# Latent attention in blocks of 1024 queries, with a ones product and transposes at the end of a block

## The diff under test

The latent stage gets a function of its own. It takes 24 blocks of 1024 queries; each of the 18 key tiles is one step, with the two halves of the queries in the two column halves of the value product. So no halves are to be added: two products with a 128x64 block of ones give the denominators in the layout of the values, VectorE takes reciprocals of 128x512 in two halves and multiplies, four transposes turn the result, and ScalarE copies it out. The ones product ("den") and the transposes ("turn") take places 18 and 27 in the round of the three score slots. The blocks are written out without loops.

```diff
--- before.py
+++ after.py
@@ -1341,6 +1341,321 @@
                 values(NKV - 1, n, n, 0)
                 folded(n - 1, n - 1)
                 folded(n, n)
+def latent_attention(nc, m, a, s, keep, kres, vres):
+    tag = "al_"
+    NP, HALVES = NT, 2
+    BLOCKS = LT * P // (HALVES * CH)
+    TOTAL = NQ * BLOCKS
+    W = HALVES * CH
+    QT = W // P
+    RING, C = 6, 3
+    spans = [(x, min(CH, T - x)) for x in range(0, T, CH)]
+    NS = len(spans)
+    NX = QT * NS
+    DEN_AT, TURN_AT, NSX = 18, 27, 3
+    AHEAD, EXTRA = (2,) * 16 + (0, 0), 2
+    ADD_D, ADD_P = (1, 3, 9, 10, 12), (5, 4, 6, 7, 8, 11, 13, 14, 15, 16, 17)
+    added_d = {j: i + 1 for i, j in enumerate(ADD_D)} | {0: 1}
+    added_p = {j: i + 1 for i, j in enumerate(ADD_P)} | {2: 1}
...
+    turn = [("max", x) for x in range(NX)]
+    turn.insert(DEN_AT, ("den", 0))
+    turn.insert(TURN_AT, ("turn", 0))
+    assert len(turn) % NSX == 0
+    groups = [[(kind, b if kind == "max" else b - 2, x, i % NSX) for i, (kind, x) in enumerate(turn)
+               if (b < TOTAL if kind == "max" else 0 <= b - 2 < TOTAL)] for b in range(TOTAL + 2)]
+    last_in, before = {}, {}
+    for group in groups:
+        for item in group:
+            before[item] = last_in.get(item[3])
+            last_in[item[3]] = item
...
+    st = [m.ps(tag + f"st{i}", (P, 2, CH)) for i in range(2)]
+    slots = [m.ps(tag + f"sx{i}") for i in range(NSX)]
+    acc = m.ps(tag + "acc")
...
+    head = lambda n: n // BLOCKS
+    group_of = lambda n: head(n) // QPK
+    tokens = lambda n: slice(CTX + n % BLOCKS * W, CTX + (n % BLOCKS + 1) * W)
+    ND, NPA = len(ADD_D), len(ADD_P)
+    def items(n):
+        at = 0
+        out = []
+        for j in range(NP):
+            extra = EXTRA if j and j % C == 0 else 0
+            out.append((range(at, at + extra), range(at + extra, at + extra + AHEAD[j])))
+            at += extra + AHEAD[j]
+        assert at == len(turn)
+        here = {turn.index((kind, x)): (kind, b, x, slot) for kind, b, x, slot in groups[n + 1]}
+        return [tuple([here[i] for i in r if i in here] for r in pair) for pair in out]
+    with nc.Block() as block:
+        @block.sync
+        def _(sp):
...
+            def row(n):
+                sp.wait_ge(negm_done, n + 1)
+                if n == 0:
+                    sp.wait_ge(zero_done, 1)
+                for i in range(QT):
+                    sp.dma_start(qb[HD:HD + 1, n % 2, i * P:(i + 1) * P].bitcast(F32), negm[:, n % 2, i:i + 1].bitcast(F32)).then_inc(row_ld[n % 2], 16)
...
+            for n in range(2):
+                load_x(n)
+                load(n)
+            row(0)
+            for n in range(TOTAL):
+                if n + 2 < TOTAL:
+                    sp.wait_ge(sx_mm, (n + 1) * NX)
+                    load_x(n + 2)
+                if n:
+                    store(n - 1)
+                if n + 1 < TOTAL:
+                    row(n + 1)
+                if n + 2 < TOTAL:
+                    sp.wait_ge(st_mm, (n + 1) * NP)
+                    load(n + 2)
...
+        @block.scalar
+        def _(act):
+            def weights(n, j):
+                k = n * NP + j
+                act.wait_ge(st_mm, k + 1)
+                if k >= RING:
+                    act.wait_ge(pv_mm, k - RING + 1)
+                    b, old = divmod(k - RING, NP)
+                    if old in added_d:
+                        act.wait_ge(add_d, b * ND + added_d[old])
+                    else:
+                        act.wait_ge(add_p, b * NPA + added_p[old])
+                nc.scalar.activation(e[:, k % RING], st[k % 2][:], ACT.Exp).then_inc(e_done, 1)
+            def out(n):
+                act.wait_ge(pv_mm, (n + 1) * NP)
+                if n >= 2:
+                    act.wait_ge(on_done, n - 1)
+                nc.scalar.activation(ot[:, n % 2, :], acc[:], ACT.Copy).then_inc(ot_done, 1)
+            def result(n, slot):
+                act.wait_ge(turn_mm, n + 1)
+                if n >= 2:
+                    act.wait_ge(stored[n % 2], 16 * HALVES * (n // 2))
+                nc.scalar.activation(o[:, n % 2].rearrange("p t b d -> p (t b d)"), slots[slot][:], ACT.Copy).then_inc(o_done, 1)
+            for n in range(TOTAL):
+                if n:
+                    out(n - 1)
+                for j in range(NP):
+                    weights(n, j)
+                    if j == 11 and n:
+                        result(n - 1, TURN_AT % NSX)
...
+        @block.gpsimd
+        def _(pool):
+            nc.gpsimd.memset(ones[:], 1.0).then_inc(ones_done, 1)
+            for n in range(TOTAL):
+                tile_e = lambda j: e[:, (n * NP + j) % RING]
+                for i, j in enumerate(ADD_P):
+                    pool.wait_ge(e_done, n * NP + j + 1)
+                    if i == 0:
+                        if n:
+                            pool.wait_ge(asum_done, n)
+                        nc.gpsimd.tensor_tensor(acc_p[:], tile_e(2), tile_e(j), ALU.add).then_inc(add_p, 1)
+                    else:
+                        pool.wait_ge(add_p, n * NPA + i)
+                        nc.gpsimd.tensor_tensor(acc_p[:], acc_p[:], tile_e(j), ALU.add).then_inc(add_p, 1)
+                pool.wait_ge(add_d, (n + 1) * ND)
+                pool.wait_ge(add_p, (n + 1) * NPA)
+                if n >= 2:
+                    pool.wait_ge(den_mm, n - 1)
+                nc.gpsimd.tensor_tensor(asum[:, n % 2], acc_p[:], acc_d[:], ALU.add).then_inc(asum_done, 1)
+        @block.vector
+        def _(dve):
+            V = nc.vector
+            V.memset(qb[HD:P].bitcast(F32), 0.0).then_inc(zero_done, 1)
+            def maxima(n, x, slot):
+                dve.wait_ge(sx_mm, n * NX + x + 1)
+                if x == 0 and n:
+                    dve.wait_ge(negm_done, n)
+                V.tensor_reduce(mx[:, x:x + 1], slots[slot][:, 0:spans[x % NS][1]], AX.X, ALU.max).then_inc(sx_max, 1)
+            def bias(n):
+                dve.wait_ge(sx_max, (n + 1) * NX)
+                if n >= 2:
+                    dve.wait_ge(row_ld[n % 2], n // 2 * (16 * QT))
+                V.tensor_reduce(negm[:, n % 2, :], mx[:].rearrange("p (s c) -> p s c", s=QT), AX.X, ALU.max, negate=True).then_inc(negm_done, 1)
...
+            def norm(n, slot):
+                dve.wait_ge(den_mm, n + 1)
+                if n:
+                    dve.wait_ge(on_done, n)
+                for i in range(2):
+                    half = slice(i * CH // 2, (i + 1) * CH // 2)
+                    V.reciprocal(rden[:, half], slots[slot][:, half]).then_inc(rden_done, 1)
+                dve.wait_ge(rden_done, 2 * n + 2)
+                dve.wait_ge(ot_done, n + 1)
+                if n:
+                    dve.wait_ge(turn_mm, n)
+                V.tensor_tensor(on[:], ot[:, n % 2, :], rden[:], ALU.mult).then_inc(on_done, 1)
+            def some(these):
+                for kind, b, x, slot in these:
+                    if kind == "max":
+                        maxima(b, x, slot)
+                    elif kind == "den":
+                        norm(b, slot)
+            some(groups[0])
+            bias(0)
+            adds = {3: (0,), 6: (1,), 12: (2, 3), 15: (4,)}
+            for n in range(TOTAL):
+                for j, (extra, ahead) in enumerate(items(n)):
+                    some(extra)
+                    for i in adds.get(j, ()):
+                        add(n, i)
+                    some(ahead)
+                    if j == 16 and n + 1 < TOTAL:
+                        bias(n + 1)
+            some(groups[TOTAL + 1])
+        @block.tensor
+        def _(pe):
+            mm = nc.tensor.matmul
+            def slot_free(item):
+                if before[item] is None:
+                    return
+                kind, b, x, _ = before[item]
+                if kind == "max":
+                    pe.wait_ge(sx_max, b * NX + x + 1)
+                elif kind == "den":
+                    pe.wait_ge(rden_done, 2 * b + 2)
+                else:
+                    pe.wait_ge(o_done, b + 1)
+            def high_scores(n, x, slot):
+                if x == 0:
+                    pe.wait_ge(x_ld[n % 2], n // 2 * 16 + 16)
+                lo, width = spans[x % NS]
+                i = x // NS
+                mm(slots[slot][:, 0:width], qx[:, n % 2, i * P:(i + 1) * P], kres[:, group_of(n), lo:lo + width], start=True, stop=True).then_inc(sx_mm, 1)
+            def scores(n, j):
+                k, p, g = n * NP + j, n % 2, group_of(n)
+                if j == 0:
+                    pe.wait_ge(q_ld[p], n // 2 * 32 + 32)
+                    pe.wait_ge(row_ld[p], (n // 2 + 1) * (16 * QT))
+                if k >= 2:
+                    pe.wait_ge(e_done, k - 1)
+                keys = slice(j * P, (j + 1) * P)
+                for b in range(HALVES):
+                    cols = slice(b * CH, (b + 1) * CH)
+                    mm(st[k % 2][:, b], kres[:, g, keys], qa[:, p, cols], start=True, stop=False)
```

(124 more changed lines are left out.)

## The program it belongs to

```python
def attend(q, k, v):
    s = jnp.einsum('bqhgd,bkhd->bhgqk', q, k, preferred_element_type=jnp.float32) * (HEAD_DIM ** -0.5)
    p = jax.nn.softmax(s, axis=-1).astype(v.dtype)
    return jnp.einsum('bhgqk,bkhd->bqhgd', p, v)
...
    y_lat = merge(blocked_attention(ql, k_all, v_all), gal, fourier_mix(ul, f_gain, w_fmix), gbl)
```

## Baseline

| what | value |
|---|---|
| time, median of 3 (lowest to highest) | 3846.14 us (3846.03 to 3846.5) |
| span of the profiled execution | 3843.2 us |
| busy over the span: PE, DVE, ACT, POOL | 92%, 57%, 33%, 39% |
| 1200 to 1400 us: PE, DVE, ACT, POOL busy | 199.93, 136.03, 84.78, 142.05 us, clock 1.00 |
| first block: 20 maxima on DVE | from 760.96 us, 11.14 us |
| first block: negated maxima, 4 row transfers issued, first score product with keys as rows | 772.13 us, 772.33 us for 2.49 us, 776.39 us |
| a transpose of 128x128 elsewhere in the kernel (median of its record) | 273 ns |
| last value product, last result multiplied | 1878.8 us, 1890.8 us |

### Profiler output for the unedited kernel

How to read it: one execution, slowest core, us unless ns; L and a number is a source line. 1 busy time by engine, 2 the same in 40 slices (tenths; PEclk the granted TensorE clock), 3 DMA queues, 4 the chain that set the end, 5 groups by cost and what they waited for, 6 DMA issues and landing times. The chain is left out here.

```text
span 3843.2 us, 51226 instructions
## 1 busy us (share of the span) xinstructions
PE 3536.2 (92%) x17340; PEld 2668.7 (69%) x17340; DVE 2201.5 (57%) x3467; ACT 1281.6 (33%) x2070; POOL 1495.5 (39%) x991
## 2 busy tenths in 40 slices
PE   6999996799999999999679879999999995999798
PEld 4787883456666666666468667888998884887586
DVE  4666634566666666666436565333334443777576
ACT  3422334334444444444220043222223331664300
POOL 1133313357776777776523321000101001444354
PEclk8999997799999999999889989999999997999899
DMA  5244537311111111111255342212211103667553
GB/s 191 91 117 129 140 91 252 119 27 33 42 34 33 33 34 34 41 34 33 73 182 181 112 146 83 71 69 72 67 62 47 58 24 118 213 218 245 210 206 139
DMA packets 313680, 394.25 MB, mean 103 GB/s; under 512 B 81964, under 2 KB 208060, under 8 KB 313360
## 3 DMA queue, kind: packets, MB, share of 16 engines
q1 hardware_dynamic: 281312, 317.34, 26.8%
q10 hardware_dynamic: 21040, 37.43, 3.1%
q0 software_dynamic: 11136, 36.98, 2.4%
HBM read 267.99 MB, written 121.20 MB: 101 GB/s over the span
## 5 line engine op out<-in xcount | busy, mean ns | idle before, releaser
L1182 DVE TENSOR_REDUCE al_mx<-al_sx 128x1 f32<-128x512 f32 (+1 forms) x960 | 562.3, 632 | 268.7 <-PE al_sx L1259 255.3
L235 PE MATMUL pj_acc<-pj_whi,pj_h_hi 128*128 128x512 f32 x1808 | 712.6, 394 | 0.0
L237 PE MATMUL pj_acc<-pj_whi,pj_h_lo 128*128 128x512 f32 x1808 | 706.9, 391 | 0.0
L236 PE MATMUL pj_acc<-pj_wlo,pj_h_hi 128*128 128x512 f32 x1808 | 706.9, 391 | 0.0
L1122 ACT ACTIVATE al_e<-al_st 128x1024 f32<-128x1024 f32 x432 | 442.6, 1025 | 577.8 <-PE al_st L1272 567.0
L637 DVE TENSOR_TENSOR pj_h_lo<-pj_hall,pj_h_hi 128x1024 fp32r<-128x1024 f32 x258 | 378.8, 1469 | 285.6 <-ACT pj_h_hi L516 285.6
L1152 POOL TENSOR_TENSOR al_acc_p<-al_acc_p,al_e 128x1024 f32<-128x1024 f32 x192 | 456.6, 2378 | 20.0 <-POOL al_acc_p L1148 0.4
L583 POOL TENSOR_TENSOR pj_wlo<-pj_wst,pj_whi 128x2048 fp32r<-128x2048 f32 x28 | 128.8, 4600 | 731.2 <-ACT pj_whi L500 731.2
L516 ACT ACTIVATE pj_h_hi<-pj_hall 128x1024 fp32r<-128x1024 f32 x258 | 270.3, 1055 | 419.4 <-PE pj_acc L237 401.6
L1281 PE MATMUL al_acc<-al_e,vres 128*64 128x512 f32 x1728 | 402.5, 601 | 0.0
L237 PEld LDWEIGHTS pj_acc<-pj_whi,pj_h_lo 128*128 128x128 f32 x1808 | 341.2, 189 | 72.0
(11 more groups left out here) (293 smaller groups left out, 5720.9 us busy)
## 6 DMA issues: line engine op xcount, KB each, us to landing
s_proj<-pj_stage SPq DMA_DIRECT2D x162, 256.0 KB, 2.0
pj_wst<-in_w ACTq DMA_DIRECT2D x28, 1024.0 KB
ml_k<-s_proj SPq DMA_DIRECT2D x36, 512.0 KB, 4.2
ml_v<-s_proj SPq DMA_DIRECT2D x36, 512.0 KB, 8.6
mo_in<-s_proj SPq DMA_DIRECT2D x34, 512.0 KB, 6.0
hm_w<-in_ada_w SPq DMA_DIRECT2D x16, 1024.0 KB, 8.9
ml_qt<-s_qt SPq DMA_DIRECT2D x32, 512.0 KB, 6.1
s_h<-ml_h POOLq DMA_DIRECT2D x32, 512.0 KB, 8.0
```

The costliest lines, as they stand in the source:

```text
L235: nc.tensor.matmul(out, s_hi, m_hi, start=start, stop=False)
L236: nc.tensor.matmul(out, s_hi, m_lo, start=False, stop=False)
L237: return nc.tensor.matmul(out, s_lo, m_hi, start=False, stop=stop)
L1182: V.tensor_reduce(mx[:, x:x + 1], slots[x % NSX][:, 0:spans[x % NS][1]], AX.X, ALU.max).then_inc(sx_max, 1)
```

## Timing with the edit

The edit cost 3.3% of the run time.

The kernel after the change took 3975.36 us (median of 4, 3972.94 to 3976.07) against 3846.32 us before (median of 4 as well), a ratio of 1.0334 with a 95% interval from 1.0314 to 1.0354: 129 us slower. The profiled span is 3974.4 us. The stage itself, from its first to its last record, went from 1134.3 us (756.9 to 1891.2) to 1261.9 us (762.1 to 2024.0), so it holds nearly all of the loss.

What follows compares the result with a forecast made beforehand. TensorE was taken to set the pace, busy 199.93 us of 200. Three waits of 5.7 us less 1.4 us of saved work made 4.3 us a block, 103 us over 24 blocks, plus about 11 us: 3960 us, range 3895 to 3990.

Steps and rivals of the forecast that it cites:

- The reciprocals: VectorE's reciprocals over 512 columns hold a score slot 3.4 us against 1.4 us of TensorE work: 2.3 us wait a block.
- The copy behind the exponential of tile 11: At tile 12 TensorE waits for the transposes' score slot until ScalarE has copied it out: 1.9 us a block.
- The eight row transfers: Eight transfers of negated maxima, in place of four, land too late for the scores: 1.5 us missing a block.
- TensorE's own work: At a block's end, 3.4 us of fold goes and 2.0 us of new products comes: 1.4 us less a block.
- The transposes: Four transposes on TensorE at a block's end, taken at 0.27 us each.
- The ones products: One pair on TensorE at a block's end, taken as a third of three value pairs' 2.80 us: 0.93 us.
- The sum: Per block, 5.7 us of new TensorE waits less 1.4 us of saved work: 4.3 us, 103 us over 24 blocks.
- The three waits: New in-order waits of TensorE in each block, 1.9, 2.3 and 1.5 us: 5.7 us together.
- the start and the end: The first block's 40 maxima, with nothing beside them, and the longer end add about 11 us.

## Looking back

### Why the forecast came out as it did

**The outcome and its main cause.** The time, forecast at 3960 us within 3895 to 3990, came out at 3975 us. The main cause is that TensorE, which had no wait at all in the steady stretch, now stands still several times in each block of 1024 queries, because a score slot or a query row comes back late. With these causes removed (copies for reciprocals, result copied earlier, row in two halves, adds one by one; the results not normalised) the kernel took 3843.6 us, the same as the 3845.8 us before: the waits, and the lower clock behind them, are worth the whole 129 us.

**The reciprocals.** The forecast was that reciprocals of 512 columns hold a score slot for 3.4 us, by an estimate of 6 ns a column: four columns had cost 182 ns and two 170. The two halves took 3.37 us. TensorE stood idle for 1.98 us, and 2.25 us passed from the start of the product ahead to that of the one that waited, 2.1 us more than without a wait; 2.3 was forecast. With plain copies in their place the kernel took 3905.4 us, 70 us less: the largest single part. What the forecast lacked was the clock: at this wait it fell to 1.2 GHz in 9 of 16 blocks, and these took 1.0 us longer than the others, 0.6 us a block over all. The Trainium skill (VectorE: DVE Perf Modes, "First, the fixed hardware budget") says that the reciprocal is a divide iterated in the hardware, with a repeat count of 8. No run here shows the repeats; what the trace shows is the price, 1726 ns for 128x256 where a copy of that shape takes 420.

**The copy behind the exponential of tile 11.** The forecast had TensorE wait for the slot of the transposes until ScalarE had copied the result out of it. The size was about right, 1.6 us idle against a forecast of 1.9, but the copy was not the only cause at that place. With the copy moved to tile 9 alone the kernel took 3975.3 us, no gain. TensorE, no longer held there, met another wait of 1.7 us at nearly the same point: VectorE's two adds at tile 12 held up the maxima, as they now began 0.07 us behind an add of GpSimd and took 4.71 us, in place of 2.84 us in the kernel after the change. With the adds moved apart as well it took 3951.0 us. The diff showed both adds at one tile, and in the trace before an add of VectorE took 2.26 us where one of GpSimd had begun just ahead of it and 1.22 us where VectorE began first; the forecast looked for one cause a place.

**The eight row transfers.** The forecast was that the row of negated maxima lands too late for the first score product of a block, by 1.5 us; 1.1 us idle was found. The eight took 5.0 us to issue, less than twice the 3.04 us of the four. With the first four sent earlier the kernel took 3953.6 us, 22 us less.

**TensorE's own work.** The forecast was 1.4 us less a block; the end of a block got 2.04 us cheaper. The transposes were mis-sized: four were taken at their record's length, 0.27 us each, and they follow one another in 0.35 us together, since a record holds its latency. The ones products took 1.0 us, against 0.93 forecast.

**The sum.** 4.3 us a block was forecast, 5.2 measured (46.01 to 51.23). The three waits came to 5.3 us in place of 5.7, and the new products saved 0.6 us more than forecast. Two things had no term: the clock, 0.6 us, and by difference about 1.4 us of smaller waits and wider distances between products. In the kernel with all the causes removed the unchanged products were still 1.6 us dearer than before, 0.6 us of it in small waits; the cause of the rest stays open. For the start and the end 11 us more were forecast. From the first maximum product to the first score product 30.8 us pass in place of 16.2, and from the last copy of the accumulator to the end of the stage 14.3 in place of 11.4, 17 us more; but the last block, which makes no next maxima, takes 39.5 us in place of 51.2 (before, the last two blocks took 42.8 in place of 46.0). The stage lost 128 us, 125 of it by the pace. So the waits were foreseen, while the closeness of the total is in part luck: parts that were missed in both directions nearly cancel.

### What to carry to other kernels

When larger blocks merge small tails into one, list for each buffer in the rotation when it is next asked for, and put the new holder's latency against the work that the in-order engine has until then; here a gain of 2.0 us in products was lost to late reciprocals, a late copy, late maxima and a late row. Removing a wait and gaining nothing does not clear it: look what stands there instead, best in a block where the first wait cannot happen. And keep an operation with a price per column in the layout with few columns: 4 reciprocals a row cost 0.18 us, and twice that for the same queries, where 512 cost 3.37.

### What the hardware showed that was not expected

The same add of 128x1024 on VectorE took 1.22 us in one place and 3.37 us in another within one kernel. In the slow place an add of GpSimd, of 2.36 us, had begun 0.07 us before it; where VectorE's began 0.05 us ahead of GpSimd's, VectorE's took 1.22 us and GpSimd's 3.41. The Trainium skill (SBUF — State Buffer, "Who interferes with whom") says that the two engines share a pair of ports under an exclusive lock, and that an instruction of VectorE with two inputs in SBUF contends with one of GpSimd that reads SBUF. The trace agrees: the excess of 2.15 us is just under one add of GpSimd, and of the two adds the one that began second was the slow one. A wait of 2 us on the reciprocals was in 9 of 16 blocks followed by products 0.43 us apart in place of 0.23, so that the stall cost 1.0 us more than its own length.
